# A decoder layer's sparse experts: token-major blocks of 16 keys in the sums buffer, and another spread of the dots

### What does this kernel compute?

```
def peer_ffn(h, peer_wq, peer_keys, peer_u, peer_v):
    q = (t @ peer_wq).reshape(T, PEER_HEADS, 2, HALF_KEY)
    sc = jnp.einsum('thpk,hpnk->thpn', q, peer_keys)
    s_top, i_top = lax.top_k(sc, TOPK)
    cand = s_top[..., 0, :, None] + s_top[..., 1, None, :]
    best_s, best_pos = lax.top_k(cand.reshape(T, PEER_HEADS, TOPK * TOPK), TOPK)
    ...                                   # idx: the slot's expert, i * 128 + j
    g = jax.nn.softmax(best_s, axis=-1)
    ...
        u = peer_u[eb]
        a = jax.nn.gelu(jnp.einsum('td,tkd->tk', xb, u), approximate=False)
        return jnp.einsum('tk,tkd->td', wb * a, peer_v[eb])
h = layer_norm(ALPHA * h + ffn, ln2_g[l], ln2_b[l])
```

### What was edited?

`s_both` is laid out in 8 blocks of 16 first keys; inside a block the tokens follow each other, and each token has its 16 keys side by side (64 bytes). So a pick reads 8 runs of 16 numbers instead of 128 numbers 512 bytes apart, ScalarE's write of a place step goes to the same runs, the copy of a pair of `peer_u` panels writes 2 numbers every 64 bytes instead of 128 side by side, and the weights of a `peer_v` panel are read 64 bytes apart instead of side by side. The last two blocks lie over the scores of the top-ks, so each waits once for 8 more top-ks instead of pair by pair.

The dots ahead of the pick steps: 9 in top-k 1, 13 after it, 10 in each of the 14 others instead of 12, and 44 between the last top-k and the first pick step; that is 206 instead of 177. The rest follows one in each step, 50 instead of 79. The second tile's addition of dots, coefficients and their turn come 13 or 14 steps sooner, and the exponentials of the softmaxes earlier among the sums' copies.

```diff
+RUN = 16
-DOTS_A_TOPK = 12
-EXP_AFTER = 5.2
+DOTS_A_TOPK = 10
+DOTS_TO_PICKS = 44
+EXP_AFTER = 4.6
...
-ADD_AT = (CHUNKS_T + 3, PICKS + 17)
-MULT_AT = (CHUNKS_T + 6, PICKS + 19)
-SCALE_AT = (CHUNKS_T + 7, PICKS + 20)
-COEF_AT = (CHUNKS_T + 9, PICKS + 22)
+ADD_AT = (CHUNKS_T + 3, PICKS + 3)
+MULT_AT = (CHUNKS_T + 6, PICKS + 6)
+SCALE_AT = (CHUNKS_T + 7, PICKS + 7)
+COEF_AT = (CHUNKS_T + 9, PICKS + 9)
...
-        def w_rows(T, i, n):
-            return s_both[:, T, i * P:(i + n) * P]
+        def w_row(T, i):
+            return s_both[:, T, 0:NKEY * P].rearrange("p (b t i) -> p b i t", t=P, i=RUN)[:, i // RUN, i % RUN, :]
 
         def tokens_of(T, t0, n):
-            return s_both[:, T, 0:NKEY * P].rearrange("p (i t) -> p t i", t=P)[:, t0:t0 + n, :]
+            return s_both[:, T, 0:NKEY * P].rearrange("p (b t i) -> p t b i", t=P, i=RUN)[:, t0:t0 + n, :, :]
...
                 for q in range(WB):
-                    last = mm(ps[:, bank, q * P:(q + 1) * P], oh[s % OHR][:, q, :], tokens_of(T, t0 + q, 1),
+                    last = mm(runs(ps[:, bank, q * P:(q + 1) * P]), oh[s % OHR][:, q, :], tokens_of(T, t0 + q, 1)[:, 0, :, :],
                               False, q == WB - 1)
...
-                        last = mm(ps[:, 2 * T + n, 0:b - a], w_rows(T, i, 1), v_raw[i % RAWS][:, a:b], False,
+                        last = mm(ps[:, 2 * T + n, 0:b - a], w_row(T, i), v_raw[i % RAWS][:, a:b], False,
                                   i == NKEY - 1)
...
             def sums_out(p):
 
                 act.wait_ge(S("up_used"), 2 * p + 2)
-                if p >= PAIRS - 2 * PH:
-                    act.wait_ge(S("topk_neg"), p - (PAIRS - 2 * PH) + 1)
-                A(s_both[:, :, 2 * p * P:(2 * p + 2) * P].rearrange("p a (i t) -> p i a t", t=P),
+                b, i = divmod(2 * p, RUN)
+                if b >= NKEY // RUN - NT and i == 0:
+                    act.wait_ge(S("topk_neg"), PH * (b - NKEY // RUN + NT + 1))
+                A(s_both[:, :, b * RUN * P:(b + 1) * RUN * P].rearrange("p a (t i) -> p i a t", t=P)[:, i:i + 2, :, :],
                   ps[:, DENSE_BANKS[p % 4], :].rearrange("p (i a t) -> p i a t", i=2, a=NT), ACT.Copy
                   ).then_inc(S("s_evac"), 1)
...
-                A(tokens_of(T, t0, WB), ps[:, SUM_BANKS[s % 2], :].rearrange("p (q i) -> p q i", q=WB), ACT.Copy
+                A(tokens_of(T, t0, WB), ps[:, SUM_BANKS[s % 2], :].rearrange("p (q b i) -> p q b i", q=WB, i=RUN), ACT.Copy
                   ).then_inc(S("w_evac"), 1)
...
             topk(1, scores_of(1), {6 + n: next_dot for n in range(9)})
+            for n in range(13):
+                next_dot()
             for u in range(2, 2 * PH):
                 topk(u, scores_of(u), {n + 1: next_dot for n in range(DOTS_A_TOPK)})
-            done = 9 + (2 * PH - 2) * DOTS_A_TOPK
+            for n in range(DOTS_TO_PICKS):
+                next_dot()
+            done = 22 + (2 * PH - 2) * DOTS_A_TOPK + DOTS_TO_PICKS
```

More of the change, by code:

```diff
@@ L347, in u_loads, with runs @@
             return NKEY // PANELS if j < PANELS else 0
-        def w_rows(T, i, n):
-            return s_both[:, T, i * P:(i + n) * P]
+        def w_row(T, i):
+            return s_both[:, T, 0:NKEY * P].rearrange("p (b t i) -> p b i t", t=P, i=RUN)[:, i // RUN, i % RUN, :]
         def tokens_of(T, t0, n):
-            return s_both[:, T, 0:NKEY * P].rearrange("p (i t) -> p t i", t=P)[:, t0:t0 + n, :]
+            return s_both[:, T, 0:NKEY * P].rearrange("p (b t i) -> p t b i", t=P, i=RUN)[:, t0:t0 + n, :, :]
+        def runs(t):
+            return t.rearrange("p (b i) -> p b i", i=RUN)
         def tile_of(s):
```

### Where does the old version spend its time?

The page is one execution under the profiler, slowest core; times in us unless marked ns, Lnnn a source line. Parts: engine busy times, 40 slices in busy tenths (PEclk is TensorE's granted clock), DMA queues, the critical chain, the costliest instruction groups (busy, mean ns, idle before and its releaser), DMA issues.

```text
span 2357.5 us, 32006 instructions
## 1 busy us (share of the span) xinstructions
PE 2225.2 (94%) x11493; PEld 1804.6 (77%) x11493; DVE 1513.8 (64%) x2210; ACT 791.2 (34%) x1139; POOL 725.7 (31%) x562
## 2 busy tenths in 40 slices
PE   8999999999999999999999999969999999999950
PEld 8999999998888888887878888858887745555520
DVE  7444455554445545555497878877789956666668
ACT  6444443434444444443111111136679800000000
POOL 0000000000000000002364546443347856676654
PEclk9999999999999999999999999989999999999975
DMA  7654555555555555557799999987778899999997
GB/s 244 174 148 143 177 181 179 178 192 183 194 186 190 179 190 185 189 186 268 246 358 409 408 400 401 409 297 244 241 251 288 287 410 410 409 410 409 409 365 267
DMA packets 248711, 641.90 MB, mean 272 GB/s; under 512 B 16761, under 2 KB 66305, under 8 KB 247809
## 3 DMA queue, kind: packets, MB, share of 16 engines
q1 hardware_dynamic: 174544, 319.46, 39.7%
q0 software_dynamic: 74048, 320.91, 36.7%
HBM read 638.19 MB, written 2.11 MB: 272 GB/s over the span
## 4 chain that ended last, share of the span: by engine, by line
PE 55%; DMA 19%; issue 13%; POOL 7%; DVE 5%; ACT 0%; DVEq 0%; POOLq 0%; ACTq 0%
PE ps L485 55%; DMA v_rows<-in_v_gathered,idx_all 10%; DMA u_rows<-in_peer_u,idx_all 9%; POOL v_rows L2062 5%; POOL u_rows L2051 2%; DVE h L1899 2%; DVE ij_all L1766 0%; DVE ohv L1762 0%; DVE junk L1842 0%; DVE ki L1732 0%; DVE scw L1733 0%; PE ps L602 0%; DVE y L1971 0%; DVE st L1958 0%; DVE y L1975 0%
## 5 line engine op out<-in xcount | busy, mean ns | idle before, releaser
L1424 DVE TENSOR_TENSOR lo<-raw,hi 128x1024 fp32r<-128x1024 f32 x344 | 420.1, 1225 | 472.3 <-ACT hi L1027 471.7
L1027 ACT ACTIVATE hi<-raw 128x1024 fp32r<-128x1024 f32 x348 | 368.3, 1059 | 538.4 <-PE ps L485 536.8
L1899 DVE SCALAR_TENSOR_TENSOR h<-v_rows,exps,h 128x1152 f32<-128x1152 f32 x256 | 363.4, 1420 | 164.4 <-DMA v_rows<-in_v_gathered,idx_all 160.0
L2051 POOL DMA_INDIRECT u_rows<-in_peer_u,idx_all x256 | 325.0, 1270 | 363.3 <-DVE junk L1842 315.8
L2062 POOL DMA_INDIRECT v_rows<-in_v_gathered,idx_all x256 | 375.7, 1468 | 183.1 <-DVE h L1899 112.3
L1842 DVE SCALAR_TENSOR_TENSOR junk<-u_rows,h 128x1280 bf16<-128x1280 f32 x256 | 380.4, 1486 | 61.0 <-DMA u_rows<-in_peer_u,idx_all 60.2
L485 PE MATMUL ps<-v_raw,s_both 128*128 128x512 f32 (+1 forms) x1024 | 387.2, 541 | 3.4 <-DMA v_raw<-in_peer_v 3.4
L485 PE MATMUL ps<-xh,hi 128*128 128x258 f32 (+2 forms) x1280 | 365.8, 286 | 0.0
L485 PE MATMUL ps<-xh,lo 128*128 128x258 f32 (+2 forms) x1280 | 363.4, 284 | 0.0
L485 PE MATMUL ps<-xl,hi 128*128 128x258 f32 (+2 forms) x1280 | 362.6, 283 | 0.0
L485 PEld LDWEIGHTS ps<-v_raw,s_both 128*128 128x128 f32 x1024 | 195.1, 191 | 195.1 <-issue 123.9
(11 more groups left out here) (259 smaller groups left out, 2655.8 us busy)
## 6 DMA issues: line engine op xcount, KB each, us to landing
raw<-in_w_in SPq DMA_DIRECT2D x96, 1024.0 KB, 5.1
v_raw<-in_peer_v SPq DMA_DIRECT2D x128, 448.0 KB, 6.8
u_pan<-in_u_panels SPq DMA_DIRECT2D x128, 384.0 KB, 7.2
raw<-in_w_in SPq DMA_DIRECT2D x64, 256.0 KB, 3.2
raw<-in_w_in SPq DMA_DIRECT2D x32, 512.0 KB, 4.7
raw<-in_p_a SPq DMA_DIRECT2D x16, 1024.0 KB, 5.1
raw<-in_p_b SPq DMA_DIRECT2D x16, 1024.0 KB, 5.1
raw<-in_w_o SPq DMA_DIRECT2D x16, 1024.0 KB, 5.1
```

The source lines that it names most:

```text
L1027: return nc.scalar.activation(o, i, f, **kw)
L1424: V.tensor_tensor(raw_lo[:, hh // 2, k4, :] if kept else lo[:, hh % SLOT_N, :, :], raw[:, hh // 2, k4, :], (kept_hi(hh) if kept else hi[:, ...
L1899: V.scalar_tensor_tensor(h1[:, T, FD - UD:UG], v_rows[n % VRING][:, :], exps[:, n:n + 1], h1[:, T, FD - UD:UG], ALU.mult, ALU.add).then_in ...
L2051: Q.indirect_dma_start(u_rows[n % UROWS][:, :], None, peer_u, bass.IndirectOffsetOnAxis(ap=idx_all[:, n:n + 1], axis=0)).then_inc(u_in[n % ...
```

### How long did it take before?

| | |
|---|---|
| time, median of 3 | 2355.27 us (2355.2 to 2356.02) |
| profiled execution: time, span | 2359.44 us, 2357.5 us |
| busy: PE, PEld, DVE, ACT, POOL | 94%, 77%, 64%, 34%, 31% |
| mean granted TensorE clock | 0.976 |
| the same in 1530 to 1568 us, with PE busy 23.07 of 38 us | 0.83 |
| last panel of `peer_u` done (first `v_raw` issued) | 1550.9 us |
| pick matmuls on `s_both` | 1573.0 to 1746.5 us |
| place matmuls | 1747.6 to 1879.1 us |
| last dot starts; first gather for an addition | 1778.2 us; 1780.5 us |
| matmuls of the `peer_v` panels, x1024 | 1882.3 to 2272.5 us |
| additions of gathered rows, x256 | 1784.9 to 2336.5 us |
| ScalarE in a pick step: square, far, units | 688, 591, 632 ns |
| ScalarE's copy of a place step into `s_both` | 1070 ns |
| weight load from `s_both` in a `peer_v` panel | 190 ns (median) |
| gathers: `u_rows`, `v_rows`, from issue to landing | 8.8, 11.2 us (median) |

### What happened to the run time?

The edit saved 2.6% of the run time.

The kernel after the change takes 2294.34 us (median of 4, 2293.68 to 2295.31) against 2355.64 us before (median of 4): a ratio of 0.974, with a 95% interval of 0.9723 to 0.9756, or 61 us less.

The account below looks back on a forecast made before the run. TensorE bounds the picking, then value-row gathers set the end. Steps start near 1615, picks end 1754, placing 1887, panels 2277, rows 2293, plus 21 us: 2314; a few us more give 2318 us, 2300 to 2345 in 8 of 10 cases.

Parts of the forecast that it names:

- The strided reads' price: Pick steps: matmuls at a 512-byte stride cost 0.239 us each, in runs of 16 0.138 us; 0.8 us off 2.72 us.
- Who bounds the step then: Pick steps: VectorE, a dot and a maximum in about 2.2 us, ScalarE (1.91 us) beneath; 64 steps take 139 us.
- When the steps start: Ahead of the pick steps: 29 more rows at 404 GB/s are 46 us, so steps start near 1615 instead of 1570.
- The placing: Place steps: keep their 132 us, since VectorE needs 1.41 + 0.69 us a step; ScalarE's faster write brings little.
- The panels and the end: Value rows: panels last 390 us to near 2277, about 10 rows remain to near 2293, plus 21 us: 2314 us.
- a lower clock and ScalarE's waiting: A few us added for TensorE's clock after 60 idle us and ScalarE holding back the last sums until top-ks finish.
- The strongest way to slower: Value panels: weight loads 64 bytes apart growing from 190 to 450 ns would make panels 461 us, end near 2375.
- What the dots ahead of the steps are worth: Ahead of the pick steps: 206 dots instead of 177, so the last dot comes at 1725 instead of 1780 us.

### Why was the prediction too cautious?

The direction was right, and so was the mechanism in the pick steps; the size was not: 37 us less was forecast (2318 us, 2300 to 2345), and 61 us less was measured (2294.34 us), below the range. Three terms of the sum were too long: when the pick steps start (a gain was left out), how long they take, and how long the placing takes (the forecast named the wrong engine there).

**The main cause.** Before the change TensorE bounded the pick steps, since its matmuls read 128 sums 512 bytes apart: 239 ns of TensorE each, and 171.9/63 = 2.73 us a step. In runs of 16 they take 134 ns, and the steps fall to 131.6/63 = 2.09 us, where VectorE is full. Shown by two runs: with the new layout alone the kernel took 2327.8 us, 29 less than before; with all of the change but the layout it took 2338.5 us, and the layout takes this to 2294.3, another 44 us (differences between runs of different sessions are uncertain by 1 to 2 us). It reaches the end of the kernel through the gathers: steps of 2.73 us moved 240 GB/s, steps of 2.09 us 317 in the same 50 us.

```profile
1650.00:1700.00 50.00, 50.00 (x278) 44.44 (x277) 39.57 (x59) 33.10 (x60) 17.59 (x18) 1.00 0.77 240
```

```profile
1650.00:1700.00 50.00, 48.43 (x370) 40.70 (x369) 50.00 (x76) 42.36 (x77) 41.54 (x25) 1.00 0.91 317
```

(Before, then after: us, then busy PE, PEld, DVE, ACT, POOL, granted clock, DMA share, GB/s.) So the last dot, and with it the first gather of a value row, comes sooner: by 27 us with the layout alone, by 69 us with the whole change. From 1855 us to the end, gathers of value rows in flight make up 63.4% of the chain of work that ended last.

The Trainium skill, "SBUF — State Buffer", section "Door 1: The DMA port swizzle", says that consecutive accesses within one 16-byte line of the memory run at full bandwidth and that each step to a new line costs. By that, runs of 64 bytes should be cheap and single f32 numbers 512 or 64 bytes apart dear; the traces agree for TensorE's moving operand (394 to 278 ns), for its weights at 64 bytes (190 to 294 ns) and for ScalarE's writes (1070 ns at 512 bytes, 1063 ns at 64 bytes, 580 ns in runs of 16). The 1063 ns are those of the copies of the key panels' sums: such a copy writes the same key of one token after the other, 64 bytes apart, and only then the neighbouring key, so it never writes two numbers of a line in a row. It grew from 597 ns, hidden under ScalarE's waiting for TensorE (1200 to 1540 us after the change):

```profile
L1033 ACT ACTIVATE s_both<-ps 128x512 f32<-128x512 f32 x61 | 64.8, 1063 | 253.4 <-PE ps L491 253.4
```

**The strided reads' price.** Forecast: 0.8 us off a pick step by the price of the one-hot matmuls, 0.138 us each. Right: they cost 0.134 us.

**Who bounds the step then.** Forecast: VectorE, a dot and a maximum in about 2.2 us, 139 us for 64 steps. The engine was right, the size was not. The trace after shows dots 2.01 us apart with a maximum in between, and 131.6 us for all. The forecast's 2.2 us is about the sum of 1.48 and 0.69 us, but neighbouring instructions of VectorE overlap in part: a dot that starts at 1649.42 us takes 1.48 us, the maximum after it starts at 1650.83 and takes 0.69, and the next dot starts at 1651.43. This is 7 us.

**When the steps start.** Forecast: 29 more rows at 404 GB/s put all in front of the steps, 46 us later, 1615 us. This was wrong: the forecast put at nothing what the 13 dots that it had moved early give back. In the profile before, VectorE waited once, for 28.6 us, for the scores of the third top-k, from about 1125 to 1154 us. The wait and two stretches of that trace (us, then busy PE, PEld, DVE, ACT, POOL, granted clock, DMA share, GB/s) show it:

```profile
DVE kv L1729 <- ACT sc_all L1027: 28.6, 1, 28.6
```

```profile
1135.00:1140.00 5.00, 5.00 (x26) 4.38 (x25) 0.00 (x0) 0.38 (x1) 0.00 (x0) 1.00 0.45 147
1140.00:1145.00 5.00, 4.37 (x25) 3.67 (x23) 0.00 (x0) 1.03 (x3) 0.00 (x0) 1.00 0.29 77
```

VectorE does nothing, and the DMA engines fall to 77 GB/s. The 13 dots put after the second top-k run in that hole. With these 13 put in front of the steps with the others the kernel took 2315.9 us, 22 more than after the change. On the other side, the dots put ahead of the steps cost more than forecast: 29 in 56 us, 1.93 us each, since that stretch runs at 340 GB/s and not at 404. With the new places but only 177 dots ahead of the steps, as before, the first maximum came at 1555.2 us, 20 us sooner than before (1575.0); the 29 dots then add 51 us (46 forecast). Together it comes 31 us later, at 1606.1 us, 9 sooner than forecast.

**The placing.** Forecast: unchanged, because VectorE needs 1.41 + 0.69 us a step; the faster write brings little. Wrong. ScalarE was the bound, with 1.07 us of copy and 0.64 + 0.63 us for one-hots in a step. Its copies and a stretch of the stage before:

```profile
L1027 ACT ACTIVATE s_both<-ps 128x512 f32<-128x512 f32 x64 | 68.3, 1070 | 0.4 <-PE ps L485 0.4
```

```profile
1790.00:1880.00 90.00, 86.16 (x519) 67.16 (x519) 88.16 (x90) 88.27 (x131) 76.28 (x46) 1.00 0.89 299
```

ScalarE is busy 88.27 of 90 us there, but VectorE is too (88.16), so the busy times alone don't name the bound; a run does. With the weights alone put back into the old layout, which makes ScalarE's copy 1074 ns again, the kernel took 2302.1 us, 8 more than after the change, and the placing 134.6 us instead of 125.4. The two VectorE instructions overlap here too: after the change a pair of them comes every 1.93 us (1819.70, 1821.62, 1823.55 us). TensorE is busy 72.20 of the last 73 us of that stage, so whether it or VectorE (72.79) bounds it now isn't separated. This is 8 us.

**The panels and the end.** Forecast: 390 us of value panels, 10 additions left, 16 us for them and 21 us for layer norm and output. Measured: 392 us, 11 left, and 2291.8 - 2255 = 37 us for all of it. Right; 76 rows were added before the panels, as forecast. The sum for the span is thus 9 + 7 + 8, less 2, or 22 us too long (2314 against 2291.8 us). The 4 us that were added for a lower clock and ScalarE's waiting, less the 2.5 us by which the measured time stands above that span, make it 24. The clock did fall, to a mean of 0.59 over the idle 56 us (0.50, the lower of its two levels, 1.2 GHz, from 1575 to 1606 us, with TensorE doing nothing), and is back at 1.00, 2.4 GHz, from 1650 us on; whether it cost anything at the head of the steps is not separated, since VectorE bounds them.

**The strongest way to slower.** Weight loads 64 bytes apart could have made the value panels longer. The forecast put the danger at 450 ns a load. They took 294 ns instead of 190, under the 383 ns that lie between two matmuls on average, and the panels took 392 us either way. The Trainium skill, "TensorE: Matmul & The Clock Gate", section "Step-by-step: what each phase is for", says that TensorE reads moving operand and weights through two separate ports and loads the next weights while a matmul runs; the traces agree.

**What the dots ahead of the steps are worth.** The forecast counted on 206 dots ahead of the steps as part of the gain, since the last one comes sooner. With 15 instead of 44 between the last top-k and the steps, and the second tile's coefficients late, the kernel took 2296.5 us, the same within its spread (2297.6 us with 44 and the coefficients late). A dot costs VectorE 1.93 us in front of the steps and 2.01 us within one, and what the panels lose in start (47 us) the additions win in number (76 instead of 47 before the panels). The rest of the spread, 10 dots in each top-k and 13 early ones, is what pays: with the layout alone the last block's write had to wait for the last top-k (TensorE idle for 32.6 us, start of the steps at 1587 us); with the new spread and the same 177 dots ahead, the steps start at 1555 us, and the time is 31 us lower. The exponentials were moved with the spread, and no run moved them alone. What the 13 early dots are worth was measured with 206 dots ahead, the 20 to 22 us told above, and not with 177.

### What carries over to other kernels?

Before a stage is called one engine's, add up all the engines' instructions of one step and look at each one's idle time; the second engine sets what a faster first one brings, and a sum of durations overstates a full VectorE by the overlap of its neighbouring instructions. When the end hangs on a stream of gathers, look for the stretches where the DMA engines are not full (77 to 147 and 240 GB/s against 404 here) and ask what brings work into them: a faster step and a few dots in an idle hole were worth 29 to 44 and 22 us, more dots in front of the steps nothing. Ask too what hole an early piece of work can fill, before it is charged at the full rate.
A layout that makes one side's reads contiguous moves the stride to the other side; it is free where that side hides it, as the weight loads did under their matmuls.

### What did the runs show of the hardware?

- ScalarE writes f32 numbers one by one 64 bytes apart no faster than 512 bytes apart: 1063 against 1070 ns for 128x512, with 597 ns for runs of 128 and 580 ns for runs of 16. The two neighbouring keys of a token that the change puts side by side are written one pass after the other, so no run here shows what pairs written in a row cost.
- TensorE reads a moving operand of 128x128 f32 at a stride of 512 bytes in 239 ns a matmul, and in runs of 16 numbers in 134 ns, as fast as side by side (138 ns).
- A weight load of 128x128 f32 with its columns 64 bytes apart takes 294 ns, side by side 190 ns; under matmuls 383 ns apart the difference didn't show.
- With hardly anything but indirect gathers in flight the DMA engines moved 330 GB/s (dots' rows of 5 KB, 1575 to 1606 us) and 354 GB/s (value rows of 4.6 KB), with plain panel loads beside them 404 to 410.
- Neighbouring instructions of VectorE overlap by 0.07 to 0.09 us: a dot (1.48 us, with 0.08 us of reading its sum) and a maximum (0.69 us) together take 2.01 us.
